# Sliding-window attention: query projection in every second batch only, with the order on VectorE and ScalarE changed to suit

**Profile.** One profiled execution on the slowest core, in us unless ns is written; L12 is line 12 of the kernel. 1 busy time (PEld: TensorE's weight loads), 2 busy tenths in 40 slices (PEclk: granted clock), 3 DMA queues, 4 the chain that ended last, 5 costly groups with the idle time before them and its releaser, 6 DMA issues.

```text
span 2006.3 us, 28849 instructions
## 1 busy us (share of the span) xinstructions
PE 1983.1 (99%) x10000; PEld 1655.1 (82%) x10000; DVE 1322.7 (66%) x1745; ACT 921.5 (46%) x1928; POOL 1202.2 (60%) x1055
## 2 busy tenths in 40 slices
PE   8999999999999999999999999999999999999998
PEld 8898988888888888878888777788888888888886
DVE  6765552688777777554666577779776776645567
ACT  6534333365555555422345455456444454432233
POOL 4443322657888898656674211463978888746566
PEclk9999999999999999999999999999999999999999
DMA  7574535835877777695853122563677667597673
GB/s 196 182 255 168 167 147 211 310 119 168 262 241 248 244 242 252 246 387 175 272 180 75 42 85 76 184 203 97 218 252 236 227 229 240 193 353 278 216 263 135
DMA packets 293652, 415.01 MB, mean 207 GB/s; under 512 B 39160, under 2 KB 216328, under 8 KB 293520
## 3 DMA queue, kind: packets, MB, share of 16 engines
q1 hardware_dynamic: 256752, 307.58, 46.8%
q10 hardware_dynamic: 35344, 100.98, 14.1%
q0 software_dynamic: 1424, 4.77, 0.8%
HBM read 259.09 MB, written 154.17 MB: 206 GB/s over the span
## 4 chain that ended last, share of the span: by engine, by line
PE 91%; DVE 4%; issue 2%; ACT 1%; SPq 1%; DMA 1%; POOL 0%; ACTq 0%; DVEq 0%; POOLq 0%
PE ps L2428 22%; PE ps L2429 22%; PE ps L2430 22%; PE ps L2339 9%; PE ps L2341 4%; PE ps L2779 2%; PE ps L2613 1%; PE ps L2614 1%; PE ps L2610 1%; PE ps L2740 1%; PE ps L2483 1%; DVE forms L1908 1%; PE ps L2799 1%; DVE mats L1809 1%; PE ps L2654 1%
## 5 line engine op out<-in xcount | busy, mean ns | idle before, releaser
L2428 PE MATMUL ps<-forms,mats 128*128 128x512 f32 x2016 | 788.4, 391 | 6.5 <-ACT part L1392 2.3
L2430 PE MATMUL ps<-forms,mats 128*128 128x512 f32 x2016 | 785.0, 389 | 0.0
L2429 PE MATMUL ps<-forms,mats 128*128 128x512 f32 x2016 | 784.5, 389 | 0.0
L1071 POOL TENSOR_TENSOR mats<-sum_a,mats 128x256 fp32r<-128x256 f32 (+2 forms) x384 | 406.0, 1062 | 359.5 <-ACT mats L1313 358.6
L2428 PEld LDWEIGHTS ps<-forms,mats 128*128 128x128 f32 x2016 | 378.4, 188 | 92.6 <-issue 12.9
L2430 PEld LDWEIGHTS ps<-forms,mats 128*128 128x128 f32 x2016 | 378.4, 188 | 79.5
L2429 PEld LDWEIGHTS ps<-forms,mats 128*128 128x128 f32 x2016 | 378.5, 188 | 76.8
L1832 DVE TENSOR_TENSOR X<-ps,X 128x512 f32<-128x512 f32 x390 | 268.2, 690 | 192.3 <-PE ps L2430 190.4
L1313 ACT ACTIVATE mats<-sum_a 128x256 fp32r<-128x256 f32 (+2 forms) x392 | 201.5, 516 | 309.5 <-PE ps L2430 294.6
L1809 DVE TENSOR_TENSOR mats<-stream_raw,mats 128x256 fp32r<-128x256 f32 (+2 forms) x302 | 281.1, 933 | 19.2 <-ACT mats L1313 18.4
L1313 ACT ACTIVATE mats<-stream_raw 128x256 fp32r<-128x256 f32 (+2 forms) x302 | 156.6, 519 | 243.1 <-PE ps L2430 240.2
(11 more groups left out here) (257 smaller groups left out, 2635.7 us busy)
## 6 DMA issues: line engine op xcount, KB each, us to landing
forms<-scratch_forms ACTq DMA_DIRECT2D x182, 512.0 KB, 5.2
scratch_forms<-prep_forms SPq DMA_DIRECT2D x161, 512.0 KB, 3.6
stream_raw<-in_w_gate_up_dram SPq DMA_DIRECT2D x88, 512.0 KB, 5.3
scratch_forms<-head_forms SPq DMA_DIRECT2D x49, 512.0 KB, 3.0
scratch_hidden<-hidden SPq DMA_DIRECT2D x84, 256.0 KB, 5.5
prep_raw<-in_w_down_dram SPq DMA_DIRECT2D x38, 512.0 KB, 5.6
stream_raw<-scratch_hidden SPq DMA_DIRECT2D x32, 512.0 KB, 4.6
forms<-scratch_forms SPq DMA_DIRECT2D x28, 512.0 KB, 5.3
```

The costliest lines, as they stand in the source:

```text
L1071: pool.tensor_tensor(blocks(m[:, q, 1, :], it.width), stream_source(it, q), blocks(m[:, q, 0, :].bitcast(F32), it.width), ALU.subtract).th ...
L2428: mm(dst, ah, bh, start=OPENS[q] and k == 0, stop=False, skip_group_check=True)
L2429: mm(dst, ah, bl, start=False, stop=False, skip_group_check=True)
L2430: m = mm(dst, al, bh, start=False, stop=k == w - 1, skip_group_check=True)
```

**Starting point.**

- time, median of 3 runs: 2008.55 us (2007.82 to 2008.69)
- profiled execution: 2007.97 us, span 2006.3 us, granted TensorE clock 0.999
- busy: PE 1983.1 us (99%), VectorE 1322.7 (66%), ScalarE 921.5 (46%), GpSimd 1202.2 (60%)
- chain that ended last: PE 91%, VectorE 4%, issue 2%
- attention, 1120 to 1160 us: PE 40.00 of 40 us, VectorE 30.29, ScalarE 25.20
- attention, 1200 to 1240 us: PE 40.00 of 40 us, VectorE 27.34, ScalarE 22.66
- waits of PE for engines, 1115 to 1285 us: for the copy of the values (L1734) 0.5 us; for a sum of a product (L1832) 0.2 us

**Computes.**

```python
def swa_sink_mixer(x, k2, v2, w_q, b_q, sinks, w_out, b_out):
    q = (x @ w_q + b_q).reshape(Bsz, nb, BLK, KVH_B, GRP_B, DH_B)      # 16 heads of 64, blocks of 128
    s = jnp.einsum('bnqkgd,bnpkd->bnkgqp', q, k2) * (DH_B ** -0.5)     # 128 queries x 256 keys
    s = jnp.where(valid, s, -jnp.inf)                                  # window of 128
    mx = jnp.maximum(jnp.max(s, axis=-1, keepdims=True), sk)           # sk: a learned sink per head
    p = jnp.exp(s - mx)
    p = p / (jnp.sum(p, axis=-1, keepdims=True) + jnp.exp(sk - mx))
    o = jnp.einsum('bnkgqp,bnpkd->bnqkgd', p, v2)
    return o.reshape(Bsz, S, NH_B * DH_B) @ w_out + b_out
```

**Modification.** The query steps of two batches are all done in the even one. In even batches VectorE scales the probabilities of batch r before it masks those of batch r-1, and in odd batches after, as before. In odd batches ScalarE copies out the values of batch r-3 before everything else of the turn. The last batches keep the old order.

```diff
--- before.py
+++ after.py
@@ -176,7 +176,8 @@
     QUERY_STEPS = [(u, half, k) for u in range(1, PAIRS) for half in range(2) for k in range(KT)]
 
     def query_done(r):
-        return QUERY_AHEAD + (len(QUERY_STEPS) - QUERY_AHEAD) * min(r + 1, BATCHES - 3) // (BATCHES - 3)
+        to = min(r + 1 + (r + 1) % 2, BATCHES - 3)
+        return QUERY_AHEAD + (len(QUERY_STEPS) - QUERY_AHEAD) * to // (BATCHES - 3)
 
     def query_steps(r):
         return QUERY_STEPS[0 if r < 0 else query_done(r - 1):query_done(r)]
@@ -1709,8 +1710,19 @@
             uses.stage(BANK_45)
             Kq = uses.stage({0: PAIRS - 1, 1: PAIRS - 1})
 
+            def out_copied(e):
+
+                act.wait_ge(oT_ready, e + 1)
+                ue, me = divmod(e, OF_PAIR)
+                act.activation(yT[:, ue, 2 * me * P:2 * (me + 1) * P], ps[:, 7, 0:2 * P],
+                               ACT.Copy).then_inc(oT_copied, 1)
+
             for r in range(BATCHES + 3):
                 u, m = divmod(r, OF_PAIR)
+                e = r - 3
+                out_first = r % 2 == 1 and 0 <= e and r < BATCHES - 2
+                if out_first:
+                    out_copied(e)
                 if r < BATCHES:
                     if r >= 2:
                         act.wait_ge(probsT_ready, r - 1)
@@ -1727,12 +1739,8 @@
                     for v, half, k in query_steps(r - 1) if r else ():
                         if k == KT - 1:
                             query_half(v, half, half, Kq[half] + v)
-                e = r - 3
-                if 0 <= e < BATCHES:
-                    act.wait_ge(oT_ready, e + 1)
-                    ue, me = divmod(e, OF_PAIR)
-                    act.activation(yT[:, ue, 2 * me * P:2 * (me + 1) * P], ps[:, 7, 0:2 * P],
-                                   ACT.Copy).then_inc(oT_copied, 1)
+                if 0 <= e < BATCHES and not out_first:
+                    out_copied(e)
                 if r < BATCHES:
                     act.wait_ge(negmax_ready, r + 1)
                     for j in range(4):
@@ -2273,8 +2281,18 @@
             cur = keepT_cur[:].unsqueeze(1).to_broadcast([P, 4, P])
             prv = keepT_prev[:].unsqueeze(1).to_broadcast([P, 4, P])
 
+            def probs_scale(r):
+
+                dve.wait_ge(probs_ready, r + 1)
+                dve.reciprocal(st[:, r % 4, 2], st[:, r % 4, 1]).then_inc(rcp_ready, 1)
+                dve.wait_ge(rcp_ready, r + 1)
+                dve.tensor_tensor(Sm[:, r % 2, :, 0:P], Sm[:, r % 2, :, 0:P],
+                                  st[:, r % 4, 2].unsqueeze(2).to_broadcast([P, 4, P]), ALU.mult
+                                  ).then_inc(probs_scaled, 1)
+
             for r in range(BATCHES + 2):
                 u, m = divmod(r, OF_PAIR)
+                scale_first = r % 2 == 0 and r < BATCHES - 3
                 if r < BATCHES:
                     if m == 0:
 
@@ -2293,6 +2311,8 @@
                     dve.tensor_reduce(st[:, r % 4, 0], Sm[:, r % 2], AX_X, ALU.max, negate=True).then_inc(negmax_ready, 1)
                     if m == 0 and 0 < u < PAIRS - LEAD:
                         write_lo(Unit(U_Q + u) + LEAD)
+                if scale_first:
+                    probs_scale(r)
                 e = r - 1
                 if 0 <= e < BATCHES:
                     dve.wait_ge(probsT_ready, e + 1)
@@ -2305,13 +2325,8 @@
                     dve.tensor_tensor(probs_prev(e), pT, prv, ALU.mult).then_inc(pt_ready, 1)
                 for q in FIRST_ADD_AT.get(r, ()):
                     add_product(first_out, q)
-                if r < BATCHES:
-                    dve.wait_ge(probs_ready, r + 1)
-                    dve.reciprocal(st[:, r % 4, 2], st[:, r % 4, 1]).then_inc(rcp_ready, 1)
-                    dve.wait_ge(rcp_ready, r + 1)
-                    dve.tensor_tensor(Sm[:, r % 2, :, 0:P], Sm[:, r % 2, :, 0:P],
-                                      st[:, r % 4, 2].unsqueeze(2).to_broadcast([P, 4, P]), ALU.mult
-                                      ).then_inc(probs_scaled, 1)
+                if r < BATCHES and not scale_first:
+                    probs_scale(r)
                 if r in FIRST_LO_AT:
                     stream_lo(first_out, FIRST_LO_AT[r])
                 if r == BATCHES - 1:
```

**Outcome.** Run time stayed within half a per cent, up by 0.31%.

The changed kernel takes 2014.33 us (median of 9 runs, 2013.59 to 2017.97) beside 2008.34 us before (9 runs of the same series, 2006.99 to 2009.32): a ratio of 1.0031, 95% interval 1.0023 to 1.0039. It is slower by 6.0 us. The profiled execution took 2015.92 us with a span of 2014.3 us, 8.0 us more than the span before. Of these 8.0 us, 2.0 lie ahead of the attention (first scores at 1118.70 and not 1116.72 us), where nothing was changed; they are put down to the scatter of runs.

A forecast was written before the change was run, and what follows sets the result against it. TensorE was taken to set the pace through the attention stretch. Saved block starts (-0.7 us), waits (+1.5) and the last batches (+0.5) gave about +1 us, 2009.5 us; range 2006.5 to 2014 us in 8 of 10 cases.

The forecast's parts named there:

- the likeliest case: Whole kernel: time within 0.2% of the kernel before, chance 71%; slower by over 0.2% 22%, faster by over 0.2% 7%.
- That TensorE bounds the stretch, and that its work stays the same: Attention stretch: TensorE has next to no gap and sets the pace; no matmul is removed, waits before total 0.5 us.
- The terms of the forecast for a pair of batches: TensorE, two batches: 2 x (1.06 + 0.52 + 1.03) + 22 x 0.24, about 10.4 us before and after.
- The block starts: TensorE query blocks: start paid once instead of twice a pair, at most 1.5 us in all; half counted, 0.7 us saved.
- The length of the chain: From odd scores to the masks that even transposes need: about 10.25 us, against 10.0 to 10.4 us for TensorE.
- The term of the waits: TensorE before even transposes: pairs with seven steps wait 0.1 to 0.3 us for masks; counted 15 x 0.1 = 1.5 us.
- A wait lengthens the pair and so spares the next one: TensorE waits in successive pairs: one pair's wait reduces the next one's; total waits counted as 1.5 us.
- The end: Last batches of the attention, where only four query steps are left: 0.5 us lost.
- The strongest way to the slow side: Chain half a microsecond longer through ScalarE's split of the query weights; each pair waits 0.4 us, 2015 us; no own chance.

**Why the prediction was wrong.**

The forecast was 2009.5 us, 2006.5 to 2014, with no change within 0.2% as the likeliest case. The time of 2014.33 us lies just above that range, and the kernel became 0.31% slower.

Some words for what follows. In turn r TensorE does the scores of batch r, then query steps (in even turns only, after the change), then the transposes of batch r-1. The transposes of an even batch, in the odd turn behind it, wait until VectorE has put the two masks on the odd batch before. The chain is the way from the end of an odd batch's scores over its softmax, the softmax and scale of the next batch, to those masks. A delay is how much later than straight behind its turn's scores such transposes start.

**The main cause.** In odd batches TensorE now has no query work, so two batches of scores come 2.7 us apart, while one softmax needs 3.8 us from its first copy to its last exponential, and a scale and a merge between. The second softmax of each pair starts late, its scale stands ahead of the masks of the first, and the even transposes need those masks. Four of the scales also fell on a GpSimd addition and took 1.6 to 2.4 us instead of 0.69. The transposes came 5.6 us late in all (turns 3 to 27). Where the query work ends, the softmax stood further behind TensorE than before, and the end of the stretch lost 1.7 us more. TensorE, which had no gap before, lost these 7.3 us and won some by fewer query blocks: the scores of batch 28 came 4.1 us late for the 5.6 us of delays, so 1.5 us. That leaves 5.8 us in the profiles, and 6.0 us by the medians. With the query columns spread as before and only the two new orders kept, the kernel took 2007.87 us. With the columns in blocks but one step of each pair left in the odd batch, the additions of GpSimd moved to odd batches, and the steps spread from batch 24 on, it took 2009.20 us, 0.02% above the kernel before in the same series, within the measurement.

**That TensorE bounds the stretch, and that its work stays the same** was right. Its busy time is 1982.3 us beside 1983.1, and its waits came back as time. (The terms of the forecast for a pair of batches add up to 10.5 us and not the 10.4 it gives; 10.40 us is what a pair took before, four turns with 15 steps in 20.80 us.)

**The block starts, counted as 0.7 us,** brought more: four batches without a wait take 20.62 us and not 20.80, 1.3 us over 29 batches, and 1.5 us by the scores of batch 28. That erred against the change and did not save the forecast.

**The length of the chain, put at 10.25 us from the odd scores to their masks,** was right where nothing disturbed it: 9.99 us (batch 13, from 1189.55 to 1199.54 us) and 10.40 us (batch 7, 1157.12 to 1167.52), the longer one where the next batch starts a pair of heads and VectorE has to blank a part first (0.27 us). TensorE's own way is 9.9 and 10.6 us by turns. In the middle, turns 7, 9, 13 and 19 had no wait, and turn 15 had 0.2 us.

**The term of the waits is the step that failed.** The forecast had each pair wait 0.1 to 0.3 us for the masks and counted the lowest of that, 15 x 0.1 = 1.5 us, on the ground that a wait spares the next pair. It was 5.6 us, for two reasons.

The first is the scale, which the forecast took as 0.17 us for the reciprocal and 0.69 us for itself everywhere. But GpSimd adds the bias row to the residual in eight pieces of 2.4 us, each released by the scores of every third batch. Before, such scores came when the scale of the batch before was as good as done. In the trace of before, the scale of batch 12 ended at 1182.43 us and the addition began at 1182.47:

```profile
1181.74 0.69 DVE L2312 TENSOR_TENSOR S_merged<-S_merged,softmax_cols 128x512 f32<-128x512 f32 x1
...
1182.47 2.41 POOL L1245 TENSOR_TENSOR X<-X,b_out_row 128x1024 f32<-128x1024 f32 x1 [12.93 <-PE ps L2779]
```

Now scores of even batches come 2.7 us behind the odd ones, and the addition lies on the scale: 2.40, 1.63, 1.62 and 2.26 us for batches 3, 9, 15 and 21. The chain grew to 10.9 to 12.3 us there. Each of these scales ended near the end of the addition: batch 9 at 1173.50, the addition at 1172.95; batch 3 at 1141.36, the addition at 1140.81. The masks (one input from PSUM, one from SBUF) took 0.68 us under the same addition.

On this the Trainium skill, in SBUF — State Buffer, section "Who interferes with whom", says that a VectorE instruction with two inputs in SBUF contends with a GpSimd instruction that reads SBUF, for a pair of ports that it calls an exclusive lock, and that one with a single SBUF input, outside the two-port modes, does not contend. The trace agrees, with the scales and the masks just named.

With the additions on odd batches the scales up to batch 22 were back at 0.69 us, the delays at 3.6 us and the time at 2012.62 us; the stretch was 1.7 us shorter. So the collisions are under a third of the loss.

The second reason is the chain itself, with no collision. It left 1.25 us at the very start (turn 3, where the two turns before it are short, 8.95 us, since turn 1 has no values to compute yet), which the forecast did not look at, and 0.2 to 0.4 us in turns 7, 11, 15, 19 and 21, with 0.9 us in turn 25, of which 0.3 us is a collision that stayed. These 3.6 us less the 0.3 are 0.25 us a pair over 13 turns: within the forecast's own 0.1 to 0.3 us, of which it took the low end. With one query step of 0.69 us between the odd scores and the even transposes and the collisions kept, the delays fell to 2.9 us (2012.08 us).

**"A wait lengthens the pair and so spares the next one"** was right, though not worth what was built on it: as the long waits in turns 5 and 17 went away with the collisions, waits of 0.2 us came up in turns 7 and 19.

**The end, counted as 0.5 us,** cost 1.7 us. It was taken for one late mask. In fact the end goes by the softmax: from the first exponentials of batch 28 to the next stage it is 24.17 us before and 24.07 us after. So what counts is when they begin, 5.9 us later than before, and not when TensorE gets to the scores of batch 28, 4.1 us later. Spread steps in the last batches gave 1.5 us of it back (2012.62 us). The order on VectorE has a part in it too: with the masks ahead of the scale again the way from the scores of batch 28 to the next stage grew by 0.9 us and not 1.7.

**The strongest way to the slow side, as it was named,** was a chain half a microsecond longer, 0.4 us of wait a pair and 2015 us. The number came close: 0.4 us a pair is what was lost on average. That was luck, for it blamed the split of the query weights on ScalarE. The splits fell in turns 4, 8 and 12, and the waits of the turns behind them were 0.68 (with a collision), 0 and 0 us; the loss was uneven, 0 to 1.25 us a pair.

**What the order on VectorE did.** With the masks ahead of the scale again the kernel took 2011.53 us. TensorE then waits for the scale in every pair, 0.18 and 0.40 us by turns, 3.9 us, but no collision adds to that. The new order with the additions moved out of the way took 2012.62 us, with 3.6 us of delays. So even with most collisions gone the new order did not beat the old one: up to the scores of batch 28 it was 0.4 us ahead in the profiles, at the next stage 0.7 us behind.

**What to carry to other kernels.**

Work that fills the gaps of a chain has to be spread by the time that each link needs: a pair of batches that fits on average can still fail at the second link. Here one step of 0.69 us, put back between the two, removed every wait that no collision made, but for 0.4 us at the start. And when a chain and the engine it feeds come out within 0.3 us of each other, as here, the low end of the range is not the one to count. When a transfer or a helper engine is released by a counter ("every third scores"), list what it will run beside after the change. And where the filling work runs out, the slower chain's position counts: compare that of the softmax, not that of the matmuls.

**What the runs showed of the hardware.**

A VectorE multiply of two SBUF operands (128x512, 0.69 us) that started 0.55 to 1.3 us behind a GpSimd addition of 2.4 us ended 0.54 to 0.56 us behind that addition's end, in all four cases of the changed kernel (batches 3, 9, 15 and 21). Alone it takes 0.69 us, so it did next to nothing while the addition ran. With the additions moved to odd batches it took 0.69 us in these four batches. Reductions (0.69 us), merges from PSUM (0.73 to 0.75 us) and masks from PSUM (0.68 us) kept their times beside it (in turn 13 of the changed kernel, where the addition runs from 1189.65 to 1192.02 us, the merge at 1190.24 took 0.75, the reduction at 1191.02 0.69 and the mask at 1191.63 0.68 us). The granted clock was 0.999 in all profiled executions, also in those where TensorE waited up to 1.2 us.
